# Two heads as two streams of chunks in the latent attentions, with score slots of three and two PSUM banks

**Profile.** One profiled execution on the slowest core, in us unless ns is written; L12 is line 12 of the kernel. 1 busy time (PEld: TensorE's weight loads), 2 busy tenths in 40 slices (PEclk: granted clock), 3 DMA queues, 4 the chain that ended last, 5 costly groups with the idle time before them and its releaser, 6 DMA issues.

```text
span 3054.0 us, 48261 instructions; the slowest of 8 cores (3047.8 to 3054.0 us)
## 1 busy us (share of the span) xinstructions
PE 2685.5 (88%) x15725; PEld 1456.4 (48%) x15725; DVE 1767.1 (58%) x2858; ACT 1688.6 (55%) x2267; POOL 843.5 (28%) x801
## 2 busy tenths in 40 slices
PE   3587999999999999878888999999687999867999
PEld 2333333336666665434443666666533444433444
DVE  5546222248946954668885894793345672455752
ACT  1355999956634623668883662561265440484430
POOL 2212000004523534342230452452100342210440
PEclk9789999999999999999999999999898999898999
DMA  8400632025575575021213567457804558441664
GB/s 158 73 6 1 97 56 42 1 28 70 66 78 73 73 75 45 11 42 25 33 29 42 70 75 81 65 75 74 207 15 56 69 67 84 40 66 14 83 69 90
DMA packets 383099, 185.15 MB, mean 61 GB/s; under 512 B 192184, under 2 KB 376456, under 8 KB 382856
## 3 DMA queue, kind: packets, MB, share of 16 engines
q0 software_dynamic: 365056, 151.01, 41.6%
q1 hardware_dynamic: 17800, 31.06, 3.1%
HBM read 317.31 MB, written 15.73 MB: 109 GB/s over the span
## 4 chain that ended last, share of the span: by engine, by line
PE 52%; DVE 19%; issue 12%; ACT 12%; DMA 3%; SPq 1%; POOL 1%; DVEq 1%; ACTq 0%; POOLq 0%
PE psall L969 25%; PE psall L1187 14%; ACT PT L1286 8%; DVE zt L1645 7%; PE psall L1055 4%; PE psall L1128 3%; PE psall L1146 2%; DVE zt L1647 2%; DVE rl L1580 1%; DVE rl L1589 1%; PE psall L1067 1%; DMA xst<-xs 1%; DVE PT L1568 1%; DVE rc L1585 1%; PE psall L1164 1%
## 5 line engine op out<-in xcount | busy, mean ns | idle before, releaser
L969 PE MATMUL psall<-h,ring 128*128 128x343 bf16 (+2 forms) x5632 | 926.1, 327 | 20.6 <-ACT h L1321 16.3
L969 PEld LDWEIGHTS psall<-h,ring 128*128 128x128 bf16 x5632 | 548.3, 97 | 398.5 <-issue 28.2
L1329 ACT ACTIVATE zt<-psall,cwT 128x341 f32<-128x341 f32 (+2 forms) x616 | 441.0, 716 | 426.4 <-PE psall L969 292.4
L1286 ACT ACTIVATE PT<-psall,negB 128x1024 bf16<-128x1024 f32 (+2 forms) x464 | 589.1, 1346 | 70.6 <-PE psall L1128 60.4
L1762 POOL TENSOR_TENSOR actT<-zt,zt 128x341 bf16<-128x341 f32 (+2 forms) x308 | 344.8, 1119 | 500.0 <-ACT zt L1336 353.7
L1187 PE MATMUL psall<-actT,ring 128*128 128x341 bf16 (+2 forms) x2816 | 468.9, 328 | 11.1 <-POOL actT L1762 10.7
L1645 DVE SCALAR_TENSOR_TENSOR zt<-psall,cwT,zt 128x341 f32<-128x341 f32 (+2 forms) x616 | 411.4, 668 | 99.5 <-ACT zt L1329 99.1
L1647 DVE SCALAR_TENSOR_TENSOR zt<-psall,cwT,zt 128x341 f32<-128x341 f32 (+2 forms) x616 | 415.8, 675 | 64.0
L1146 PE MATMUL psall<-PT,VA 128*128 128x512 bf16 (+3 forms) x1440 | 331.7, 342 | 56.1 <-DVE QA L1594 55.0
L1187 PEld LDWEIGHTS psall<-actT,ring 128*128 128x128 bf16 x2816 | 274.9, 98 | 203.0 <-issue 20.7
L1651 DVE SCALAR_TENSOR_TENSOR xT<-psall,modT,xT 128x342 f32<-128x342 f32 (+1 forms) x128 | 78.8, 617 | 355.1 <-PE psall L1187 355.0
(11 more groups left out here) (186 smaller groups left out, 2588.0 us busy)
## 6 DMA issues: line engine op xcount, KB each, us to landing
ring<-w_up POOLq DMA_DIRECT2D x132, 512.0 KB, 7.7
ring<-w_down POOLq DMA_DIRECT2D x48, 704.0 KB, 8.4
ring<-w_mod POOLq DMA_DIRECT2D x24, 1024.0 KB, 9.9
xst<-xs SPq DMA_DIRECT2D x16, 512.0 KB, 8.6
ys<-xst SPq DMA_DIRECT2D x16, 512.0 KB, 5.0
ring<-w_in_even POOLq DMA_DIRECT2D x4, 1024.0 KB, 16.8
ring<-w_in_odd POOLq DMA_DIRECT2D x32, 128.0 KB, 5.0
ring<-w_out_odd POOLq DMA_DIRECT2D x16, 256.0 KB, 6.7
```

Of the source, the lines that this page charges most:

```text
L969: last = mm(out, lhsT=l, rhs=r, start=(i == 0), stop=(i == len(pairs) - 1))
L1286: ac(out=b["PT"][s["x"] % 4][:, lo:hi], in_=score_banks(st, s["p"], lo, hi), func=AF.Exp, bias=negB[:, st.L:st.L + 1], scale=0.125).then_i ...
L1329: ac(out=zt(st, s["x"])[:, 0:ln], in_=bank5(s["m"])[:, 1:1 + ln] if st.S else pair(s["m"]), func=AF.Identity, bias=cwT[:, st.L, 3, jc:jc + ...
```

**Old kernel.**

| | before |
|---|---|
| time, median of 2 | 3056.52 us (3055.52 to 3057.53) |
| profiled execution, its time | 3055.54 us |
| its span, slowest core | 3054.0 us (cores 3047.8 to 3054.0) |
| PE busy | 2685.5 us (88%) |
| DVE busy | 1767.1 us (58%) |
| ACT busy | 1688.6 us (55%) |
| POOL busy | 843.5 us (28%) |
| ACT exponentials of the attentions (L1286) | 589.1 us, 464 instructions |
| PE scores (L1128) | 171.6 + 165.3 us, 1440 matmuls |
| PE values (L1146) | 331.7 us, 1440 matmuls |

**Reference program.**

```python
def attend(q, k, v, mask=None, sink=None):
    s = jnp.einsum('bqhgd,bkhd->bhgqk', q, k, preferred_element_type=jnp.float32) * (HEAD_DIM ** -0.5)
    if mask is not None:
        s = jnp.where(mask, s, NEG)
    if sink is not None:
        sk = jnp.broadcast_to(sink.astype(jnp.float32)[None, :, :, None, None], s.shape[:-1] + (1,))
        p = jax.nn.softmax(jnp.concatenate([s, sk], axis=-1), axis=-1)[..., :-1]
    else:
        p = jax.nn.softmax(s, axis=-1)
    return jnp.einsum('bhgqk,bkhd->bqhgd', p.astype(v.dtype), v)
...
# latent, layer 0: k_all = [k_rot (2048), cached (512)], dense
# latent, layer 1: |kpos - qpos| <= 128 of the latent keys, and all 512 cached ones
for layer in range(DEPTH):
    ...
    xs = xs + mod_s[2] * out_s
    xs = xs + mod_s[5] * conv_ffn(adaln(xs, mod_s[3], mod_s[4]), w_up[layer], conv_w[layer], conv_b[layer], w_down[layer])
```

**Patch.** In the latent attentions the two heads of a tile c become two streams of chunks, the second 10 chunks (layer 0) or 3 chunks (layer 1) behind the first, merged one by one. Score matmuls read 64 rows of KT and QA, rows 0 to 63 for one head and 64 to 127 for the other; KTb is not made for latent stages. Score slots alternate between three and two banks (a slot of three gives its last bank to a modulation block where one is due), and a slot can hold chunks of both heads. Accumulators are three. The local keys of layer 1 are three chunks, in the middle of the unit's seven, and are masked chunk by chunk; the loop over c is inside that over the blocks of 512 queries. The context attentions keep their form.

```diff
@@ -154,19 +154,17 @@
         return ld
 
 
-def groups_latent(st, rg):
-
-    def full(kbs):
-        return dict(banks=len(kbs), lo=0, hi=512 * len(kbs), mask=False, ch=[(kb, 0, 512, 512 * i) for i, kb in enumerate(kbs)])
+def chunks_latent(st, rg):
+
+    def full(kb):
+        return dict(kbs=[(kb, 0, 512, 0)], mask=None)
 
     if st.even:
-        kbs = [16, 17, 18, 19] + list(range(16))
-        return [full(kbs[i:i + 3]) for i in range(0, 20, 3)]
+        return [full(kb) for kb in [16, 17, 18, 19] + list(range(16))]
     k0 = 4 * rg
-    band = [(k0 - 1, 0, 128, 0), (k0 + 1, 0, 384, 128), (k0, 0, 256, 512), (k0 + 3, 256, 256, 768), (k0 + 2, 128, 384, 1024), (k0 + 4, 384, 128, 1408)]
-    band = [b for b in band if 0 <= b[0] < 16]
-    local = dict(banks=3, lo=128 if rg == 0 else 0, hi=1408 if rg == 3 else 1536, mask=True, ch=band)
-    return [local, full([16, 17]), full([18, 19])]
+    band = [[(k0 + 1, 0, 384, 128), (k0 - 1, 0, 128, 0)], [(k0, 0, 256, 0), (k0 + 3, 256, 256, 256)], [(k0 + 2, 128, 384, 0), (k0 + 4, 384, 128, 384)]]
+    band = [dict(kbs=[k for k in kbs if 0 <= k[0] < 16], mask=j) for j, kbs in enumerate(band)]
+    return [full(16), full(17), *band, full(18), full(19)]
 
 
 SQ_FIRST = "adgadgad"
@@ -459,7 +457,8 @@
                     run_pipe(active, keys + values + gates, nxt)
                     if st.even:
                         active.append([g_gate(st, sink), 1])
-                    o.add("ktb", st=st)
+                    if not S:
+                        o.add("ktb", st=st)
                     run_pipe(active, queries, nxt)
                 else:
                     run_pipe(active, keys + queries + caches + values + gates, nxt)
...
@@ -534,33 +509,54 @@
                 u["two_back"] = u["n"] - 2 if u["n"] > units[0]["n"] + 1 else None
                 done_units[(u["c"], u["q0"])] = u["n"]
 
-            if S and not st.even:
-
-                def slot_local(g):
-                    x, xf = o.tile("PTL", 2, ("p_pv", g))
-                    return x % 2, xf
-
-                def slot_ctx(i):
-                    def take(g):
-                        _, xf = o.tile(f"PTC{i}", 1, ("p_pv", g))
-                        return 2 + i, xf
-                    return take
-
-                back = None
-                for u in units + [None]:
-                    cur = []
-                    for i in range(3):
-                        if u:
-                            if i == 0:
-                                begin_unit(u)
-                            it = emit_att(u, u["groups"][i], i == 1, i == 0, slot_local if i == 0 else slot_ctx(i - 1))
-                            cur.append(it)
-                            if i == 1:
-                                o.add("mask", st=st, g=cur[0]["g"], x=cur[0]["x"], gr=cur[0]["gr"])
-                        if back:
-                            old = back[(1, 2, 0)[i]]
-                            finish(emit_pv(old), old["g"], [])
-                    back = cur
+            if S:
+                streams = []
+                for hf in range(2):
+                    streams.append([])
+                    for rg in range(4):
+                        for c in range(st.NQC):
+                            u = dict(c=c, hf=hf, q0=rg * 512, nq=512)
+                            chs = chunks_latent(st, rg)
+                            streams[hf] += [dict(u=u, kbs=ch["kbs"], mask=ch["mask"], first=i == 0, last=i == len(chs) - 1) for i, ch in enumerate(chs)]
+                behind = 10 if st.even else 3
+                todo = []
+                for i in range(len(streams[0]) + behind):
+                    todo += streams[0][i:i + 1] + (streams[1][i - behind:i - behind + 1] if i >= behind else [])
+                every = (2 * len(todo) // 5 - 8) // len(ml1)
+                gi, at = 0, 0
+                while at < len(todo):
+                    wide = o.count.get("score", 0) % 2 == 0
+                    tail = o.num("mod") if wide and ml1 and gi // 2 % (every // 2) == every // 2 - 1 else None
+                    size = 3 if wide and tail is None else 2
+                    chunks = todo[at:at + size]
+                    at += size
+                    for ch in chunks:
+                        if ch["first"]:
+                            u = ch["u"]
+                            u["n"] = o.num("unit")
+                            u["two_back"] = u["n"] - 2 if u["n"] > todo[0]["u"]["n"] + 1 else None
+                    g = o.num("att")
+                    p, pf = o.tile("score", 2, ("a_x", g), *([("d_mod", (tail, 1))] if tail is not None else []))
+                    x, xf = o.tile("PT", 4, ("p_pv", g))
+                    o.add("att", st=st, g=g, p=p, pf=pf, x=x, xf=xf, chunks=chunks)
+                    if tail is not None:
+                        ld = ml1.pop(0)
+                        o.need(ld)
+                        ld["done"] = ("p_mod", tail)
+                        o.add("mod", n=tail, L=ld["L"], blk=ld["blk"], ld=ld, bank=2, pf=())
+                    pend.append(dict(g=g, x=x, chunks=chunks))
+                    if len(pend) > lag or at >= len(todo):
+                        for old in [pend.pop(0)] if at < len(todo) else pend:
+                            for ch in old["chunks"]:
+                                if ch["first"]:
+                                    ch["u"]["acc"], ch["u"]["accf"] = o.tile("acc", 3, ("d_f", (ch["u"]["n"], "f")))
+                            o.add("pv", st=st, **old)
+                            for ch in old["chunks"]:
+                                if ch["last"]:
+                                    o.add("f1", st=st, u=ch["u"], g=("u", ch["u"]["n"]))
+                                    o.add("f2", st=st, u=ch["u"])
+                    o.add("masks", st=st, g=g, x=x, chunks=chunks)
+                    gi += 1
             else:
                 for u in units:
                     begin_unit(u)
...
@@ -846,8 +842,6 @@
             b["tS"] = ar.alloc("tS", [128, 16], F32)
         b["sh"] = b["tF"][3][:].bitcast(BF16).rearrange("p (c n) -> p c n", c=KC)
         ar.top = before_h
-        if not own_ktb:
-            b["KTb"] = ar.alloc("KTb", [128, st.NKC, st.TK], BF16)
         if not st.even:
             ar.top, attn_top = rope_at, ar.top
         b["PT"] = [ar.alloc("PT", [128, 1536], BF16) for _ in range(4)]
@@ -898,7 +892,7 @@
     flat = psall[:, :, :].rearrange("p b n -> p (b n)")
 
     def acc_banks(st, a):
-        at = 3072 + 512 * (a % 2) if st.S else 2048 + 1024 * (a % 2)
+        at = 2560 + 512 * (a % 3) if st.S else 2048 + 1024 * (a % 2)
         return flat[:, at:at + (512 if st.S else 1024)]
 
     def score_banks(st, p, lo, hi):
@@ -1113,6 +1107,35 @@
                 for g in range(4):
                     i = mm(aux_bank(s["a"])[:, g * 128:(g + 1) * 128], lhsT=vq(s)[:, g * 128:(g + 1) * 128], rhs=wsT[:, g, :], start=True, stop=True)
                 i.then_inc(*sg["p_vb"].mark((s["n"], "pm")))
+            elif k == "att" and s["st"].S:
+                b, at = buf[(s["st"].grp, s["st"].L)], 1536 * (s["p"] % 2)
+                for name, key in s["pf"]:
+                    pe.wait_ge(sg[name], key)
+                for j, ch in enumerate(s["chunks"]):
+                    u = ch["u"]
+                    p0 = 64 * u["hf"]
+                    for kb, c0, ncol, pc in ch["kbs"]:
+                        i = mm(flat[:, at + 512 * j + pc:at + 512 * j + pc + ncol], lhsT=b["KT"][p0:p0 + 64, u["c"] // 4, kb * 128:(kb + 1) * 128],
+                               rhs=b["QA"][p0:p0 + 64, u["c"], u["q0"] + c0:u["q0"] + c0 + ncol], start=True, stop=True)
+                i.then_inc(*sg["p_s"].mark(s["g"]))
+            elif k == "pv" and s["st"].S:
+                b = buf[(s["st"].grp, s["st"].L)]
+                pe.wait_ge(sg["a_x"], s["g"])
+                for j, ch in enumerate(s["chunks"]):
+                    u = ch["u"]
+                    if ch["mask"] is not None:
+                        pe.wait_ge(sg["g_m" if ch["mask"] == 2 else "d_m"], (s["g"], j))
+                    if ch["first"]:
+                        for name, key in u["accf"]:
+                            pe.wait_ge(sg[name], key)
+                    v0 = 64 * u["hf"]
+                    for n, (kb, c0, ncol, pc) in enumerate(ch["kbs"]):
+                        i = mm(acc_banks(s["st"], u["acc"])[:, c0:c0 + ncol], lhsT=b["VA"][:, kb, u["c"] // 4, v0:v0 + 128],
+                               rhs=b["PT"][s["x"] % 4][:, 512 * j + pc:512 * j + pc + ncol], start=ch["first"] and n == 0, stop=ch["last"] and n == len(ch["kbs"]) - 1)
+                    if ch["last"] or j == len(s["chunks"]) - 1:
+                        i.then_inc(*sg["p_pv"].mark(s["g"]))
+                    if ch["last"]:
+                        sg["p_pv"].now[("u", u["n"])] = sg["p_pv"].n
             elif k == "att":
                 st, u = s["st"], s["u"]
                 b = buf[(st.grp, st.L)]
...
@@ -1132,17 +1155,13 @@
```

(58 more changed lines are left out.)

**Predicted.** The prediction took ScalarE's exponentials to bound layer 0, and VectorE and ScalarE to be near their limit in layer 1. Its terms, +8 - 21 - 6 = -19 us, gave about 3038 us, range 3012 to 3072 us.

**Effect.** New time over old: 1.0047, so close to no change.

The kernel takes 3073.0 us after the change and 3058.4 us before it (medians of 11 and 10 runs): 0.47% slower, ratio 1.0047, 95% interval 1.0036 to 1.0058. The profiled execution took spans of 3060.9 to 3070.7 us on its cores, where the one before took 3047.8 to 3054.0 us.

What follows compares the result with a forecast made beforehand.

Steps and rivals of the forecast that it cites:

- the step that VectorE and ScalarE are near their limit but still let a unit fall to 3.75 us: Layer 1 latent attention: 4.08 us a unit falls to 3.75 us with some waiting left, saving 21 us over 64 units.
- masks "needed later": Layer 1: masks needed later, with cheaper scores and a third accumulator, should let ScalarE run closer to 3.64 us a unit.
- That a third accumulator lets it run closer: Layer 1: a third accumulator, with cheaper scores and later masks, should bring ScalarE closer to 3.64 us a unit.
- Layer 0, +8 us forecast: Layer 0 latent attention: exponentials set the pace; eight instead of seven a unit lose 4 to 15 us, taken as +8.
- its side remark: Layer 0: TensorE time saved by pairs of half-row matmuls is off the path; no size given.
- the 6 us for the strip and the key copies: First layer 1 unit no longer waits for the strip mask, and key copies fall away: an estimated 6 us saved.
- The rival: Both latent stages: row halves do not overlap, changes cost 0.1 us, TensorE limits; about 3080 us; no separate chance given.

**Why the prediction was wrong.**

The prediction was 3038 us with a range to 3072 us; measured were 3073.0 us, and slower where faster was forecast. Lengths are from the first to the last exponential of a latent attention; a unit is one head and 512 queries; waits are given for a stretch of 200 us inside layer 1. The steps of the prediction:

- **Main cause of the slowdown: layer 1, where the step that VectorE and ScalarE are near their limit but still let a unit fall to 3.75 us, 21 us saved in 64 units, failed.** The stage went from 254.6 to 263.1 us (4.1 us a unit). In the kernel before, VectorE was not near its limit but at it: 17.6 of 20 us busy, and the rest was gaps of 0.1 us between operations that depend on each other, with no other engine to wait for. With the sink's one small addition left out, the stage before fell from 254.6 to 237.9 us. So nothing that relieves TensorE or ScalarE could shorten it; only less time on VectorE could. The base of the step was high too: 4.08 us a unit and 262 us for the stage were taken, where it took 254.6 us, 3.98 a unit, so 6 to 7 of the 21 us were never there to save.
- **The masks are what turned a gain into a loss.** With the masks left out on both sides, the new form takes 227.2 us and the old 237.8 us, so half rows, slots, streams and accumulators gain 10.6 us. With masks it is 263.1 against 254.6 us. Two things keep the masked form long, and with either left in place it stays long. First, a mask stands in VectorE's order behind a normalization of 3 us; TensorE, three groups on, waited 31 us in 200 for masks, ScalarE then waited 26 us for scores, and VectorE itself 17 us. Second, GpSimd's mask of 1.15 us holds up VectorE's masks and its sink addition. With the values put four groups behind the scores in place of three, the first wait fell to 12 us, but one of 16 us for the normalization came back, as VectorE's operations grew until it was full, and the stage took 266.1 us. With GpSimd's mask left out alone it took 258.6 us. With both done it took 233.7 us.
- The prediction noted masks "needed later" as a help and never asked where they stand in VectorE's order, or what GpSimd does meanwhile. VectorE's masks were also cut from one operation into two, and grew from 33.0 to 39.5 us over 49 units. Little of that is the cut: with GpSimd's mask left out the two pieces took 34.4 us for 49 units. In all VectorE's work fell by the change, from 3.51 to 3.40 us a unit, since the sink's addition no longer met GpSimd's mask (0.23 us, from 0.49). So it is the waits that made the stage longer, and not more work.
- **That a third accumulator lets it run closer was right as a wait and empty as time.** TensorE's wait for the normalization, 27 us in 200, vanished, and 31 us of waiting for the masks stood in its place. A wait that a full engine causes moves to the next thing asked of that engine.
- **Layer 0, +8 us forecast, was +5.5 us: sound.** ScalarE sets the pace; 261 exponentials stand where 224 stood. Start to start, three banks take 1.423 us and two 0.996 us at best in the trace, so 0.427 us for a bank and 0.143 us for an instruction: 37 x 0.143 = 5.3 us. But its side remark, that what half rows save on TensorE is off the path, was wrong. The old kernel with groups of three and two banks alone took 343.0 us for that stage, 25 us more. In its trace three full-row scores take 0.81 us, and the exponential behind a two-bank one comes 0.21 us later than in the new kernel, where three half-row scores take 0.60 us. So the shorter scores are what keeps the stage at 324 us; that is read from the traces, and no run has them without the rest.
- **Of the 6 us for the strip and the key copies some 2 came.** From the last exponential of layer 0 to the first of layer 1 it is 725.5 us after and 727.4 us before (core 0), and over the eight cores 0.0 to 4.4 us less, 2.4 in the mean; the first exponential of layer 0 comes at 297.0 us after and 296.6 before. So the copies had been on the path for little. Nor does a gain from the strip mask show: the first 21 banks of layer 1 took 11.5 us after the change and 10.5 us before it.
- **The rival, that the two row halves do not overlap and that each change between half and full rows costs TensorE 0.1 us, had one half right.** Two half-row matmuls of 512 columns, one on each half, start 4 ns apart (median of 161 pairs) and take 0.39 us together, where one takes 0.38 us: they overlap. A change does cost: two scores and the change to values take 0.33 us start to start, three values and the change back 0.75 us, against 0.65 us for three without a change. Two values take 0.54 us and three scores 0.53 us (medians), each with its change. For five chunks that is 0.33 + 0.53 + 0.54 + 0.75 = 2.15 us, and full rows need 2 x (0.65 + 0.43) = 2.16 us. TensorE's time from start to start did not move; only the scores come sooner and the values take longer. But TensorE became the limit in neither stage: without masks the new form, with all its changes, took 227.2 us in layer 1. That this rival's 3080 us lie nearer to the measured time than the forecast is chance. The Trainium skill, page TensorEngine Tiling (Array Packing), section Key Properties, says that changing the tiling mode drains TensorE; this trace agrees in that each change between half and full rows costs time, 0.1 us.

**What to carry to other kernels.**

An engine is full when its busy time and the gaps between its own dependent operations fill the stretch and nobody is named as its releaser; its busy share alone, here 88%, does not say so. Before moving waits about in a fixed order of steps, ask of each short operation on the full engine what long one stands ahead of it, and what runs on GpSimd in the same moment. Where two obstacles hold the same stage, taking away either may show almost nothing (here 3 us more and 4.5 us less, against 29 us less for both); test them together too before calling one harmless.

**What the runs showed of the hardware.**

- **GpSimd holds up some operations of VectorE and not others.** In the kernel before (core 5, 1400 to 1600 us) the sink's addition took 0.62 us in the mean where it overlapped GpSimd's mask (34 of 50) and 0.23 us elsewhere. In the kernel with four groups of distance the 128x256 mask took 0.72 us with and 0.29 us without. Which began first decides: there the 128x512 mask took 1.10 us in the mean where GpSimd's mask was already running (7 times) and 0.42 us, as long as alone, where VectorE had begun first (12 times). The transposes (0.71 us), the reciprocal (0.25 us) and the product with an operand in PSUM (0.69 us) took the same beside it. The Trainium skill, page SBUF — State Buffer, section Who interferes with whom, says that a VectorE instruction with two SBUF inputs contends with a GpSimd instruction that reads SBUF, and that one in a 2-port mode, which `tensor_scalar` can enter, contends with GpSimd too; whoever issues first holds the shared ports and the other waits. The masks, with two SBUF inputs, and the product with an operand in PSUM agree with it, and so does the order. That the sink's addition, a `tensor_scalar`, ran in a 2-port mode is not seen in the trace; its growth would fit.
- **An exponential overlaps the one before it.** It lasts 1.54 us for three banks and 1.11 us for two, but the next starts after 1.423 and 0.996 us when its scores are ready, about 0.12 us before its end. The Trainium skill, page ScalarE: Activation LUTs, section What ACT_TABLE_LOAD costs, gives some 93 ns for this overlap; 0.12 us is what the trace shows.
- **A low clock can last on a busy TensorE.** With half-row scores that never stand side by side, core 0 stayed at 1.2 GHz (granted clock 0.50) until about 470 us, with TensorE busy 19.4 us or more of each 20 us from 320 us on, and then went to 2.4 GHz. Before that, from 300 to 320 us, TensorE had been busy for 14.8 us of 20 at the same 0.50. The kernel after, with pairs of half rows, was at 1.00 from 320 us on. Why the one stayed low is open.
